# Splitting buffers of dilated keys and values cut from three to two, and the order of the products around them

**Profile.** How to read it: one execution, slowest core, us unless ns; L and a number is a source line. 1 busy time by engine, 2 the same in 40 slices (tenths; PEclk the granted TensorE clock), 3 DMA queues, 4 the chain that set the end, 5 groups by cost and what they waited for, 6 DMA issues and landing times.

```text
span 592.1 us, 7372 instructions; the slowest of 8 cores (589.3 to 592.1 us)
## 1 busy us (share of the span) xinstructions
PE 573.3 (97%) x3090; PEld 446.4 (75%) x3090; DVE 312.1 (53%) x466; ACT 166.9 (28%) x205; POOL 73.4 (12%) x115
## 2 busy tenths in 40 slices
PE   6899999999999999999999999999999999999994
PEld 3688888888888888888888889996678869643452
DVE  3998755475566575465635245454235778340111
ACT  4434432142143043034122223224134342120010
POOL 0223010110110111111100000006960000000000
PEclk9999999999999999999999999999999999999999
DMA  8999267757667666766754249489999789999991
GB/s 225 334 324 335 97 190 244 217 183 241 216 201 226 214 219 210 213 224 218 236 172 125 71 127 302 129 251 295 316 331 319 226 270 331 336 342 338 342 334 68
DMA packets 26770, 141.97 MB, mean 240 GB/s; under 512 B 3137, under 2 KB 3521, under 8 KB 16498
## 3 DMA queue, kind: packets, MB, share of 16 engines
q1 hardware_dynamic: 18674, 112.14, 59.4%
q0 software_dynamic: 8064, 29.36, 15.2%
HBM read 141.23 MB, written 0.26 MB: 239 GB/s over the span
## 4 chain that ended last, share of the span: by engine, by line
PE 87%; DMA 7%; DVE 3%; issue 0%; ACT 0%; SPq 0%; POOL 0%; DVEq 0%; ACTq 0%
PE bank L1122 24%; PE bank L1123 24%; PE bank L1124 24%; PE bank L1263 8%; DMA whi<-in_w_stream 6%; PE bank L1275 2%; DMA xT<-in_xt 2%; PE bank L1449 1%; PE bank L1369 1%; DVE h L728 1%; DVE tmpA L721 1%; PE bank L1298 1%; PE bank L1337 1%; PE bank L1348 0%; DVE tmpB L761 0%
## 5 line engine op out<-in xcount | busy, mean ns | idle before, releaser
L1122 PE MATMUL bank<-h,whi_lo 128*128 128x512 f32 (+2 forms) x336 | 127.1, 378 | 0.1
L1123 PE MATMUL bank<-h,whi_lo 128*128 128x512 f32 (+2 forms) x336 | 126.5, 376 | 0.0
L1124 PE MATMUL bank<-h,raw_lo 128*128 128x512 f32 x288 | 112.0, 389 | 0.0
L733 DVE SCALAR_TENSOR_TENSOR ada_ring<-ada_ring,c_row 128x1024 f32<-128x1024 f32 x56 | 68.0, 1223 | 79.2 <-DMA ada_ring<-in_ada_t 79.2
L688 DVE TENSOR_TENSOR raw_lo<-raw,whi_lo 128x2048 fp32r<-128x2048 f32 (+1 forms) x32 | 71.1, 2224 | 51.3 <-ACT whi_lo L483 51.3
L483 ACT ACTIVATE whi_lo<-raw 128x2048 fp32r<-128x2048 f32 (+1 forms) x32 | 59.5, 1860 | 82.7 <-DMA raw<-in_w_stream 79.3
L1122 PE MATMUL bank<-hid,whi_lo 128*128 128x512 f32 (+1 forms) x220 | 76.4, 347 | 0.0
L1123 PE MATMUL bank<-hid,whi_lo 128*128 128x512 f32 (+1 forms) x220 | 76.2, 347 | 0.0
L1124 PE MATMUL bank<-hid,raw_lo 128*128 128x512 f32 (+1 forms) x220 | 76.2, 347 | 0.0
L1122 PEld LDWEIGHTS bank<-h,whi_lo 128*128 128x128 f32 x336 | 63.2, 188 | 12.6 <-issue 1.0
L1123 PEld LDWEIGHTS bank<-h,whi_lo 128*128 128x128 f32 x336 | 63.2, 188 | 11.2
(11 more groups left out here) (287 smaller groups left out, 764.2 us busy)
## 6 DMA issues: line engine op xcount, KB each, us to landing
raw<-in_w_stream SPq DMA_DIRECT2D x41, 1024.0 KB, 7.5
ada_ring<-in_ada_t POOLq DMA_DIRECT2D x56, 512.0 KB, 5.4
rawz<-in_w_stream SPq DMA_DIRECT2D x8, 1024.0 KB, 10.7
rawy<-in_w_stream SPq DMA_DIRECT2D x8, 1024.0 KB, 12.0
ada_pro<-in_ada_t SPq DMA_DIRECT2D x7, 1024.0 KB, 11.5
rawx<-in_w_stream SPq DMA_DIRECT2D x7, 1024.0 KB, 9.0
whi<-in_w_stream SPq DMA_DIRECT2D x5, 1024.0 KB, 20.3
lead<-in_w_stream SPq DMA_DIRECT2D x8, 512.0 KB, 13.6
```

The lines of the kernel that those rows point to most:

```text
L733: return dve.scalar_tensor_tensor(out=w_, in0=w_, scalar=1.0, in1=c_row[:, :], op0=ALU.mult, op1=ALU.mult, accum_out=mod[:, at:at + 1])
L1122: pe.matmul(out_, a[0], b[0], start=first, stop=False)
L1123: pe.matmul(out_, a[0], b[1], start=False, stop=False)
L1124: return pe.matmul(out_, a[1], b[0], start=False, stop=last)
```

**Timings so far.**

- time, median of 3 runs: 593.79 us (593.2 to 593.86)
- the profiled execution, its own time: 593.95 us
- its span on the slowest core, core 1 (all cores): 592.1 us (589.3 to 592.1)
- TensorE matmul busy: 573.3 us, 97%
- VectorE busy: 312.1 us, 53%
- ScalarE busy: 166.9 us, 28%
- DMA: 141.97 MB, mean 240 GB/s
- the chain that ended last: PE 87%, DMA 7%, DVE 3%

**Task.**

```python
def hybrid_mixer(h, w_in, forget_bias, w_branch_a, w_branch_b, w_out):   # h: (1, 512, 1024)
    proj = h @ w_in
    qa, ka, va, qb, kb, vb, f_logit, ga, gb = jnp.split(proj, offsets, axis=-1)
    # A: dilated window attention, groups (window, dilation) = (128,1), (512,4), (2048,16), 4 heads of 64 each
    for g, (window, dilation) in enumerate(DIL_GROUPS):
        o, lse = dilated_window_attention(qa[:, :, g], ka[:, :, g], va[:, :, g], slopes[g], window, dilation)
        ...
    y_a = (softmax over groups of lse, times the outs).reshape(bsz, seq, 256) @ w_branch_a
    # B: forgetting attention, 8 heads of 64
    y_b = forgetting_attention(qb, kb, vb, f_logit + forget_bias) @ w_branch_b
    merged = jax.nn.sigmoid(ga) * y_a + jax.nn.sigmoid(gb) * y_b
    return merged @ w_out
```

**Change tried.** The rounded halves of K0, K12, V12 and V0 alternate between two buffers (`whi0` and `whi1`) in place of taking turns in three. The third, `whi2`, serves as a landing buffer for slot 29 of the stream once the second half of the forgetting attention's values is computed. The other late landing buffers move along by one slot, `whi0` takes slot 40, and `whi1` a slot behind V0. The stream's order becomes K12, BRB1, K12B, V12, BRB2, V12B, V0, and TensorE's order with it, so that a branch product or a transpose lies between most pairs of split halves. Scores of the dilated groups come behind both halves of V12. K0 goes to PSUM banks 0 and 1 (before: 0 and 5), V12 to bank 0 (5), V0 to banks 5 and 1 (0 and 1). ScalarE and VectorE have their splits moved to match.

```diff
-M_BRB1, M_BRB2, M_V12, M_V0, M_BRA, M_OUT, M_GU2 = 21, 22, 23, 25, 26, 27, 31
+M_BRB1, M_K12B, M_V12, M_BRB2, M_V12B, M_V0, M_BRA, M_OUT, M_GU2 = 20, 21, 22, 23, 24, 25, 26, 27, 31
...
-MORE_RAW = (27, 29, 30, 31, 38, 40) + tuple(range(42, 51))
+MORE_RAW = (27, 29, 30, 31, 32, 40) + tuple(range(42, 51))
...
-        raw_late = [raw_c, x_halves[0], raw_fox, raw_v, whi_f[0], whi_f[1]] + raw_h + [whi_f[2], x_halves[1]] + raw_a
+        raw_late = [raw_c, whi_f[2], x_halves[0], raw_fox, raw_v, whi_f[0]] + raw_h + [whi_f[1], x_halves[1]] + raw_a
...
-        v12_used = [(slot_used, N_FFN1 + M_V12 + 1 + i_) for i_ in range(2)]
-        free_late = [(scores_read, 1), (scores_ready, 4), (scores_read, 4), (pv_done, 4)] + v12_used + [h2_used] * 5 + [(pv_done, 6)] * 4
+        fvy_used, v12_used = (slot_used, N_FFN1 + M_FVY + 1), (slot_used, N_FFN1 + M_V12B + 1)
+        free_late = [(scores_read, 1), fvy_used, (scores_ready, 4), (scores_read, 4), (pv_done, 4), v12_used] + [h2_used] * 5 + [(pv_done, 6)] * 4
...
+        hi_index = {n_: i_ % HIS1 for i_, n_ in enumerate(HIS)}
+        for i_, m_ in enumerate(KV[KV.index(M_K0):]):
+            hi_index[N_FFN1 + m_] = i_ % 2
...
-            return whi_f[HIS.index(n) % HIS1][1][:, 0:SIZES[n]]
+            return whi_f[hi_index[n]][1][:, 0:SIZES[n]]
...
-        K0_BANKS = (0, 5)
+        K0_BANKS, V0_BANKS = (0, 1), (5, 1)
...
@@ ScalarE @@
             hi(slot(M_K12))
             exp_tile(0)
             exp_tile(1)
-            hi(slot(M_K12 + 1))
             evac_pt(0)
...
             evac_pt(3)
+            hi(slot(M_K12B))
             hi(slot(M_V12))
-            hi(slot(M_V12 + 1))
-            copy_y(M_K12 + 1, 5, T)
+            copy_y(M_K12B, 5, T)
+            hi(slot(M_V12B))
             hi(slot(M_V0))
@@ VectorE @@
             lo(slot(M_K12))
-            lo(slot(M_K12 + 1))
             y_evac(0)
             dve.wait_ge(slot_used, slot(M_K0) + 1)
             for f in range(2):
                 dve.tensor_scalar(k0[:, f, :], banks[K0_BANKS[f]][:, 0:NEAR], 0.125, None, ALU.mult).then_inc(kv_evac, 1)
+            lo(slot(M_K12B))
             lo(slot(M_V12))
             shift_sum(0)
             shift_sum(1)
-            lo(slot(M_V12 + 1))
             dve.wait_ge(turned, 3)
             dve.tensor_scalar(k12[:, :, :], banks[1][:, :].rearrange("p (f t) -> p f t", f=4), 0.125, None, ALU.mult).then_inc(t_used, 1)
+            lo(slot(M_V12B))
             lo(slot(M_V0))
             shift_sum(2)
             bias_tile(4)
             shift_sum(3)
-            dve.wait_ge(slot_used, slot(M_V12 + 1) + 1)
-            dve.tensor_copy(v12[:, :], banks[5][:, :]).then_inc(kv_evac, 1)
+            dve.wait_ge(slot_used, slot(M_V12B) + 1)
+            dve.tensor_copy(v12[:, :], banks[0][:, :]).then_inc(kv_evac, 1)
@@ TensorE @@
-            def first_block(m, second):
+            def first_block(m, bank, second):
 
-                kv_ready(m + second)
+                kv_ready(m)
                 for kk in range(4):
                     k = kk + 4 * second
-                    last = mm3(banks[5][:, :], hb(h2, k, 0, P), w(slot(m + second), kk * T, T), k == 0, k == KC - 1)
+                    last = mm3(banks[bank][:, :], hb(h2, k, 0, P), w(slot(m), kk * T, T), k == 0, k == KC - 1)
                 last.then_inc(slot_used, 1)
...
             pe.wait_ge(y_copied, 2)
+            pe.wait_ge(t_used, 2)
             pe.wait_ge(kv_evac, 10)
             keys_0(range(0, 4))
...
             keys_0(range(6, KC))
-            pe.wait_ge(kv_evac, 12)
-            first_block(M_K12, 0)
-            first_block(M_K12, 1)
+            first_block(M_K12, 5, 0)
             pe.wait_ge(y_ready, 1)
             pe.wait_ge(scores_read, 3)
             own(M_BRB1, 2, y_own, (2, 3), D, 2, 5)
+            first_block(M_K12B, 5, 1)
+            pe.wait_ge(kv_evac, 12)
+            first_block(M_V12, 0, 0)
             turn_copied(2, 4)
             own(M_BRB2, 2, y_own, (4, 5), D, 2, 5)
-            first_block(M_V12, 0)
+            first_block(M_V12B, 0, 1)
             scores(4)
-            first_block(M_V12, 1)
             scores(5)
             kv_ready(M_V0)
-            values_of(M_V0, 0, (0,), NEAR0, NEAR // P)
+            values_of(M_V0, V0_BANKS, (0,), NEAR0, NEAR // P)
             turn_probs(4)
...
@@ the order of the weights in memory @@
-    s += halves(w_mix, COL_K + GW) + rows2(w_b) + halves(w_mix, COL_V + GW) + [cut(w_mix, 0, KC, COL_V, GW)]
+    keys, values, branch = halves(w_mix, COL_K + GW), halves(w_mix, COL_V + GW), rows2(w_b)
+    s += [keys[0], branch[0], keys[1], values[0], branch[1], values[1], cut(w_mix, 0, KC, COL_V, GW)]
```

More of the change, by code:

```diff
@@ L62 @@
 N_SLOTS = N_FFN1 + N_POST
-KV = (M_FK, M_FK + 1, M_FVX, M_FVY, M_K0, M_K12, M_K12 + 1, M_V12, M_V12 + 1, M_V0)
+KV = (M_FK, M_FK + 1, M_FVX, M_FVY, M_K0, M_K12, M_K12B, M_V12, M_V12B, M_V0)
 LOADS = (M_FK, M_FK + 1, M_FVX) + tuple(range(M_FK)) + tuple(m for m in range(M_GB, N_POST) if m != M_FVX)
 RAWS1, HIS1 = 3, 3
-MORE_RAW = (27, 29, 30, 31, 38, 40) + tuple(range(42, 51))
+MORE_RAW = (27, 29, 30, 31, 32, 40) + tuple(range(42, 51))
 LEAD = 4
@@ L321, in hi_free @@
                 return after_h1
-            turn = HIS.index(n) - HIS1
-            return (slot_used, HIS[turn] + 1) if turn >= 0 else None
+            users = [p for p in HIS[:HIS.index(n)] if hi_index[p] == hi_index[n]]
+            return (slot_used, users[-1] + 1) if users else None
         def rounded(n):
@@ L1019, in _ @@
             dve.wait_ge(v0_half, 1)
-            dve.tensor_copy(v0[:, 0:2, :], banks[0][:, 0:2 * GW].rearrange("p (b e) -> p b e", b=2)).then_inc(kv_evac, 1)
+            dve.tensor_copy(v0[:, 0:2, :], banks[V0_BANKS[0]][:, 0:2 * GW].rearrange("p (b e) -> p b e", b=2)).then_inc(kv_evac, 1)
             shift_sum(7)
@@ L1024, in _ @@
             dve.wait_ge(slot_used, slot(M_V0) + 1)
-            dve.tensor_copy(v0[:, 2, :], banks[1][:, 0:GW]).then_inc(kv_evac, 1)
+            dve.tensor_copy(v0[:, 2, :], banks[V0_BANKS[1]][:, 0:GW]).then_inc(kv_evac, 1)
             y_evac(1)
@@ L1391, in keys_fox, with values_of @@
                         last.then_inc(slot_used, 1)
-            def values_of(m, bank, blocks, t0=0, n=TB):
+            def values_of(m, to, blocks, t0=0, n=TB):
                 for b in blocks:
                     for k in range(KC):
-                        last = mm3(banks[bank + b // 2][:, b % 2 * GW:(b % 2 + 1) * GW], hb(h2, k, t0 + b * P, t0 + (b + 1) * P),
+                        last = mm3(banks[to[b // 2]][:, b % 2 * GW:(b % 2 + 1) * GW], hb(h2, k, t0 + b * P, t0 + (b + 1) * P),
                                    w(slot(m), k * GW, GW), k == 0, k == KC - 1)
@@ L1492, in _ @@
             kv_ready(M_FVY)
-            values_of(M_FVY, 4, (0, 1))
+            values_of(M_FVY, (4, 5), (0, 1))
             scores(0)
             scores(1)
-            values_of(M_FVY, 4, (2, 3))
+            values_of(M_FVY, (4, 5), (2, 3))
             turn_copied(1, 3)
@@ L1519, in _ @@
             own(M_BRB1, 2, y_own, (2, 3), D, 2, 5)
+            first_block(M_K12B, 5, 1)
+            pe.wait_ge(kv_evac, 12)
+            first_block(M_V12, 0, 0)
             turn_copied(2, 4)
             own(M_BRB2, 2, y_own, (4, 5), D, 2, 5)
-            first_block(M_V12, 0)
+            first_block(M_V12B, 0, 1)
             scores(4)
-            first_block(M_V12, 1)
             scores(5)
             kv_ready(M_V0)
-            values_of(M_V0, 0, (0,), NEAR0, NEAR // P)
+            values_of(M_V0, V0_BANKS, (0,), NEAR0, NEAR // P)
             turn_probs(4)
-            values_of(M_V0, 0, (1,), NEAR0, NEAR // P).then_inc(v0_half, 1)
+            values_of(M_V0, V0_BANKS, (1,), NEAR0, NEAR // P).then_inc(v0_half, 1)
             turn_probs(5)
-            values_of(M_V0, 0, (2,), NEAR0, NEAR // P)
+            values_of(M_V0, V0_BANKS, (2,), NEAR0, NEAR // P)
             values(4)
```

**Estimate beforehand.** The prediction took the last stage to be bound by the weight stream at 325 GB/s. It summed 3.2 us of closed hole less 1.1 us to a gain of 2.1 us, for 591.7 us, range 589.8 to 594.2.

**Outcome.** Change in run time: +0.23%.

The change made the kernel 0.23% slower: 595.95 us against 594.76 us for the kernel before beside it, as medians; the ratio is 1.0023 with a 95% interval of 1.0013 to 1.0033. Beside the kernel before a second time, the same changed kernel came to a ratio of 1.0010 (0.9999 to 1.0021), at a median of 594.76 us, and that difference is not clear of noise. The ratios leave out executions in which one die ran at a lower clock (633 and 657 us among the 22 of the changed kernel). The forecast was 2.1 us faster.

The account below looks back on a forecast made before the run.

Parts of the forecast that it names:

- The hole in the stream: Idle DMA time in the 5 us from 470 us, 3.3 us; one more 1 MB landing buffer closes 3.2 us.
- The wait for K0's evacuation: TensorE's 1.1 us wait goes off its path, since K12 no longer shares a bank with K0.
- The subtraction of V12B, 1 us late for TensorE: VectorE's 2.2 us subtraction, behind the transposed keys and with two splitting buffers, comes about 1 us late for TensorE.
- the sum: The forecast gain: 3.2 us of stream lead less 1.1 us gives 2.1 us.
- 3.2 us of stream lead: One slot of 1.05 MB moved into the hole from 470 us, at 325 GB/s.
- all losses together: The 1.1 us subtracted from the 3.2 us, with no breakdown given.
- two losses that it names: V12B's subtraction about 1 us late for TensorE, and a stream bubble of about 1 us just before V0 ends.
- TensorE's idle time as a limit: Only 2.5 us idle from 560 to 580 us, so TensorE can't follow a stream much more than that ahead.
- The softmax that it feared: Dilated scores start some 2 us later, so their softmax may hold up V0, which ends at 504.85 us.
- The bubble ahead of V0: A queue 1 MB further along may run dry just before V0's end frees buffers, about 1 us.
- The forecast of the other side: Later scores and V12B push V0's end back 4 us, the stream stands dry longer: 595.0 us; chance of slower 0.14.

**Why the prediction was wrong.**

**The main cause.** The kernel has two paths to its end, TensorE's order of work and the stream of weights, and its end is the later of the two. Before the change the stream was the later one by about 2 us: TensorE waited 1.5 to 3.5 us for weights in the last stage, 2.0 us on the core with the shortest span. The change sped up the stream and slowed TensorE. Counted from the end of the forgetting attention's values, the loads behind V0 go out after 46.9 us in place of 45.8, on every core. TensorE's work in that stretch is the same (44.8 and 44.7 us busy); its waits grew from 1.1 to 2.1 us. From there it needs 83.9 us even if no weight is late, and that holds a third new wait of 0.6 to 0.7 us, for the last block of V0's product to be copied out of its bank. That sets a floor of 130.8 us, where the kernel before took 131.7 us in the mean over cores, bound by the stream. Of the 3.2 us that the stream was to gain, at most 0.9 us could show. When only TensorE's two new waits ahead of these loads were taken away (by subtracting V12B ahead of taking the transposed keys, and by putting the second tile of dilated scores behind the first block of V0), the whole stretch fell to 129.9 us, and the kernel took 593.82 us, 0.9991 of the kernel before (0.9979 to 1.0004), where the changed kernel took 595.95 and 594.76 us, 1.0023 and 1.0010 of it.

**The hole in the stream: right.** The prediction had 3.3 us of idle DMA time from 470 us closed by one more 1 MB landing buffer. The DMA share there went from 0.34 to 0.95, and the cores moved 13.8 MB in place of 12.7, in the mean, up to the V0 load.

**The wait for K0's evacuation: right.** The prediction took a wait of 1.1 us off TensorE's path, and it is gone. With the new banks alone in the kernel before, the loads behind V0 came 1.4 us earlier, after 44.4 us, and the whole stretch took 130.7 us. The sum of the prediction has no term for this gain, though.

**The subtraction of V12B, 1 us late for TensorE: right in size, wrong in weight.** The prediction let TensorE wait 1 us for it, and it is 1.1 us. The chain on core 4 shows how: the transposes end at 490.93 us, VectorE then takes the keys, and only then subtracts.

```profile
490.48 0.45 PE bank L1301 x4
490.95 0.69 DVE k L1008
491.64 2.21 DVE rawy_lo L691
493.89 0.50 PE bank L1125
```

**The step that failed: the sum.** The prediction took 3.2 us of stream lead, took 1.1 us off for all losses together, and called the rest the gain. It does not say how 1.1 us comes about; two losses that it names, of 1 us each, make 2 us. But gain and loss lay on different paths: the stream's lead counts only down to TensorE's floor, and every wait of TensorE raises that floor. It named TensorE's idle time as a limit and read it as 2.5 us from 560 to 580 us, which is one core's figure (the eight cores had 1.1 to 2.5 us), and did not take from it the microsecond that TensorE would arrive later. It also missed a wait of 0.6 to 0.7 us behind V0, for V0's last block, and one of 1.0 us ahead of it, for the second tile of dilated scores, whose banks VectorE still reads because nothing lies between the two tiles any more. The softmax that it feared held nothing up as the kernel stood, since TensorE never waits there for dilated probabilities; only with the other two waits gone did it cost 0.6 us.

**The bubble ahead of V0: foreseen, too small.** The estimate was 1 us. The DMA engines stand idle for 2 to 4 us around the load behind V0, and on half of the cores the stream then starts slowly: 1.5 to 1.7 MB in the next 8 us, against 2.7 MB before. Those cores lost the whole megabyte that they had gained, and TensorE waited for weights in the last stage on seven of the eight such cores of two profiled executions. They took 131.6 to 133.4 us in one execution and 131.0 to 131.7 in the other, against 130.8 for cores that TensorE bound. This is a second and smaller cause, and it was not isolated. With the extra landing buffer taken back the stop is much shorter and the stretch is 131.0 us, but that takes the lead away too; with TensorE's waits mended as well, the kernel without the stop was the slower one (130.8 against 129.9 us).

**What is shown and what stays open.** Shown is that the gain is absent, and why: with the path mended the landing buffer is worth 0.9 us in the trace (129.9 with it, 130.8 without it, one profiled execution each, and mean core spans of 589.1 and 590.0 us), with the path as changed nothing (131.1 to 131.8 with it, 131.0 without it). TensorE's floor does not make the kernel slower than before, as it lies 0.9 us below what the kernel before took. So the 1.2 us by which the median rose are not settled. The mean of the core spans rose by only 0.7 us in one comparison (591.1, against 590.4 for the kernel before beside other kernels) and not at all in the other (590.5 both), while the slowest core, which the time is read from, rose by 1.6 and 0.6 us. Late cores have a part in this. In the profiled execution two cores were 4 us late before the changed region, where their granted clock was 0.62 to 0.69 from 15 to 25 us, and such late cores occur in the kernel before as well. Late cores, with a mean clock of 0.991 to 0.993, were 16% of the changed kernel's core spans in the first comparison, 9% in the second, and 7 to 11% in the kernel before. It may also be that a kernel bound by its stream makes up part of such lateness and one bound by TensorE less. The spans lean that way, since late cores lay 3.3 to 4.0 us above the undisturbed ones in the changed kernel and 2.4 to 2.8 us in the kernel before, but with the landing buffer taken back, bound by TensorE too, they lay 1.8 us above. No run was made to test it.

**The forecast of the other side** had the end of V0 pushed back by 4 us and a time of 595.0 us. V0 moved by only 1.1 us. The stream did stand dry there, for 2 to 4 us against the 3.3 us that the change closed, but what held the gain down was TensorE's floor, which this forecast did not have. That the time came out near its number is luck.

The Trainium skill, "Perfetto Trace Analysis", section "Optimization Strategy" under its performance opportunities, says that a kernel can have "multiple regimes, where the most-contended engine changes over time". This trace agrees and adds that the change itself can move the border: in the last stage TensorE waited 1.5 to 3.5 us for weights before, and not at all on three of eight cores after.

**What to carry to other kernels.**

Where two paths end within a few microseconds of each other, a sum of gains and losses over both is not a forecast: write down each path's own end after the change and take the later one, on the quickest core and on the slowest. More landing room for a weight stream is worth only as much as the consumer's slack, less what its reordering costs the consumer, so mend the consumer's waits in the same step; and ask how long the stream can live on what is queued when its next buffers all come free at one event.

**What the runs showed of the hardware.**

After standing idle the stream started again within a microsecond on half of the cores and later on the others. In two profiled executions of the changed kernel the DMA share passed one half 0.75 to 1.0 us behind the load on eight core spans and 1.25 to 2.5 us behind it on the other eight, read in steps of a quarter of a microsecond. On core 4 the load was issued at 510.03 us, and the share was 0.06 in the microsecond from 510, 0.00 from 511 and 0.73 from 512. On core 2 it was issued at 504.62 us:

```profile
504.00:505.00 1.00, 1.00 (x11) 1.00 (x11) 1.00 (x1) 0.00 (x0) 0.00 (x0) 1.00 0.14 57
505.00:506.00 1.00, 0.48 (x5) 0.28 (x3) 1.00 (x3) 0.00 (x0) 0.00 (x0) 1.00 0.36 123
506.00:507.00 1.00, 0.91 (x8) 0.91 (x9) 0.04 (x1) 0.00 (x0) 0.00 (x0) 1.00 0.83 270
```

The Trainium skill, "DMA: Bandwidth & Descriptors", section "Latency and other measured facts", gives about 600 ns to the first byte for loads issued like these. Core 2 is near that; on core 4 the share stayed at zero for longer, and there the measurement decides.

The late ones are also the slow ones: 249 to 279 GB/s from 4 to 9 us behind the load in the first execution, at a DMA share of 0.99 to 1.01, against 293 to 400 GB/s. They come in pairs. Of cores 0 and 1, 2 and 3, 4 and 5, 6 and 7, exactly one was slow, with 1.5 to 1.8 MB in the 8 us behind the load against 2.1 to 2.7 MB, in both executions of the changed kernel and in the one with TensorE's waits mended, and in all 12 pairs it was the one that issued this load later, each counted from its own start. This looks as if the two cores of a pair shared something that the first to ask takes; no run tested it.

The time from the forgetting values to the V0 load repeated within 0.1 us over all cores and executions of a kernel, while whole spans differed by up to 8 us between cores. A wait of 1 us can be read with certainty from such a stretch when the total can't show it.
